# First chunk's key projections of the next sequence moved among the last down products

### Which function is being tuned?

```python
def reference(x, ...):                      # x: (32, 2048, 1024)
    m = token_mixer(x, ...)
    h = layer_norm(ALPHA * x + m, ln1_g, ln1_b)
    f = (jax.nn.silu(h @ w_gate) * (h @ w_up)) @ w_down      # hidden 2816
    return layer_norm(ALPHA * h + f, ln2_g, ln2_b)

def token_mixer(u, ...):
    z = u @ w_in                            # q, k, v of both mixers, and the gates
    qa, ka, va, qn, kc, vc, ksl, vsl, kw, vw, g_nsa, g_merge = split(z)
    # mixer A: window 128 with sinks, on rotated q and k
    oa = banded_attention(rope(qa), rope(ka), va, 128, sinks)
    # mixer B: compressed, selected and window branches
    kcmp = gelu((blocks(kc) + pe_k) @ w1_k + b1_k) @ w2_k
    vcmp = gelu((blocks(vc) + pe_v) @ w1_v + b1_v) @ w2_v
    o_cmp, p_cmp = compressed_attention(qn, kcmp, vcmp)      # plain q
    idx = select_blocks(p_cmp)
    o_slc = selected_attention(rope(qn), rope(ksl), vsl, idx)
    o_win = banded_attention(rope(qn), rope(kw), vw, 512, None)
    ob = gated sum of the three
    y = sig(gm0) * (oa @ w_proj_a) + sig(gm1) * (ob @ w_proj_b)
    return y @ w_out
```

### Which lines change?

The key projections of chunk 0 leave the prologue and join the projections among the down products; these are now 19 for 16 down products, so that three of the downs are followed by two. The loads of rotated queries, plain queries and keys that belong to this block are put, in the plan, behind the first compression product and the last down product. The key loads of chunk 0 wait for the previous sequence's last down product, and the compressed value products state their wait for the last gelu.

```diff
@@ half, rope_set @@
-            self.task("sp", ("ql", n), ("ql", n), 0.62, self.stored(n) + room, 1, 2.1)
+            self.task("sp", ("ql", n), ("ql", n), 0.62, self.stored(n) + room + self.later(), 1, 2.1)
+
+    def later(self):
+        return [("pe", ("c1", 0, 0)), ("pe", ("dn", 8, 1))] if self.block == -2 else []
...
             self.task("sp", ("qz", n), ("qz", n), 0.62, [("qd", self.z_of[n, h]) for h in range(2)] +
-                      self.query_score("c", k - 2, tc), 1, 2.1)
+                      self.query_score("c", k - 2, tc) + self.later(), 1, 2.1)
@@ comp_out @@
-            self.dense(("cva", g), 0.3)
+            self.dense(("cva", g), 0.3, [("h1", 1, 1)])
@@ overlap @@
         self.query_set(0, 3)
+        self.keys(0)
         for kv in range(2):
...
-        for x in downs:
+        for i, x in enumerate(downs):
             self.lane["D"].append(x)
-            item = early[0].item if early else None
-            while early and early[0].item == item:
-                self.lane["D"].append(early.pop(0))
+            for j in range(2 if i % 5 == 2 else 1):
+                item = early[0].item if early else None
+                while early and early[0].item == item:
+                    self.lane["D"].append(early.pop(0))
+        self.lane["D"] += early
@@ prologue @@
         for kv in range(2):
             for hc in range(2):
                 self.comp(kv, hc)
-        self.keys(0)
         for tt in range(4):
             self.value(tt)
@@ sp_rotated_load @@
+            if tc == 0 and sq > 0:
+                sp.wait_ge(s["p_dense"], s["p_dense"].at(sq - 1, self.last_down(sq - 1)))
@@ pe_item, cva @@
+            pe.wait_ge(s["v_h1"], s["v_h1"].at(sq, 1, 1))
```

### Where does the old version spend its time?

The page is one execution under the profiler, slowest core; times in us unless marked ns, Lnnn a source line. Parts: engine busy times, 40 slices in busy tenths (PEclk is TensorE's granted clock), DMA queues, the critical chain, the costliest instruction groups (busy, mean ns, idle before and its releaser), DMA issues.

```text
span 4275.1 us, 82506 instructions; the slowest of 8 cores (4253.8 to 4275.1 us)
## 1 busy us (share of the span) xinstructions
PE 4045.5 (95%) x27576; PEld 2048.3 (48%) x27576; DVE 1882.3 (44%) x4209; ACT 1628.2 (38%) x2117; POOL 1136.2 (27%) x1471
## 2 busy tenths in 40 slices
PE   5689999999989999999998999999999999999999
PEld 2345544444445554444445555444445555544444
DVE  3346644241545554333254564434234466442414
ACT  2456762101156675211126667420113566722010
POOL 2553322121244432100025443200013443310101
PEclk8899999999999999999999999999999999999999
DMA  9685436988555543543345554344244654244321
GB/s 170 157 204 158 133 76 155 165 180 189 161 142 164 151 126 95 165 123 99 107 149 158 156 141 120 114 158 119 89 128 130 181 155 134 79 144 158 103 75 69
DMA packets 385424, 585.74 MB, mean 137 GB/s; under 512 B 129364, under 2 KB 204372, under 8 KB 381560
## 3 DMA queue, kind: packets, MB, share of 16 engines
q1 hardware_dynamic: 358744, 513.65, 40.0%
q0 software_dynamic: 26272, 66.82, 10.2%
HBM read 519.99 MB, written 130.60 MB: 152 GB/s over the span
## 4 chain that ended last, share of the span: by engine, by line
PE 86%; DMA 6%; ACT 3%; issue 2%; SPq 2%; DVE 1%; POOL 0%; ACTq 0%; DVEq 0%; POOLq 0%
PE bpair L1706 45%; PE bpair L1754 14%; PE bpair L1865 5%; PE bpair L1732 5%; PE bpair L1740 5%; PE bpair L1842 4%; ACT pt L1891 3%; DMA query_rows<-ro 2%; PE bpair L1838 2%; PE bpair L1829 2%; PE bpair L1713 1%; PE bpair L1819 1%; DMA plain_rows<-zq 1%; DMA stB<-key_rows 1%; PE bpair L1747 1%
## 5 line engine op out<-in xcount | busy, mean ns | idle before, releaser
L1706 PE MATMUL bpair<-xT,wring 128*128 128x512 bf16 x9344 | 2134.6, 381 | 76.6 <-DVE t L2113 28.6
L1706 PEld LDWEIGHTS bpair<-xT,wring 128*128 128x128 bf16 x9344 | 905.9, 98 | 1149.9 <-issue 112.9
L1891 ACT ACTIVATE pt<-bpair 128x1024 bf16<-128x1024 f32 x1012 | 1005.5, 1027 | 406.4 <-PE bpair L1842 137.1
L1959 ACT ACTIVATE t<-bpair 128x512 f32<-128x512 f32 x352 | 210.6, 598 | 1305.1 <-PE bpair L1706 1305.1
L1754 PE MATMUL bpair<-Wd,actv 128*128 128x512 bf16 x2816 | 616.6, 379 | 0.9 <-DVE row L2054 0.9
L2085 DVE TENSOR_TENSOR actv<-t,bpair 128x512 bf16<-128x512 f32 x352 | 241.8, 687 | 835.2 <-PE bpair L1706 835.2
L1865 PEld LDWEIGHTS bpair<-V,pt 128*128 128x128 bf16 x7584 | 329.6, 98 | 220.8 <-issue 120.8
L1754 PEld LDWEIGHTS bpair<-Wd,actv 128*128 128x128 bf16 x2816 | 275.5, 98 | 333.4 <-issue 1.4
L1865 PE MATMUL bpair<-V,pt 128*128 128x65 bf16 x7584 | 376.7, 194 | 49.5 <-ACT pt L1891 45.7
L1333 POOL TENSOR_SCALAR sb_lnst<-sb_lnst 128x1 f32<-128x1 f32 x128 | 38.6, 302 | 1155.5 <-DVE sb_lnst L2064 1155.5
L2054 DVE SCALAR_TENSOR_TENSOR row<-row,bpair 128x512 f32<-128x512 f32 x256 | 175.1, 685 | 374.9 <-PE bpair L1754 266.1
(11 more groups left out here) (122 smaller groups left out, 3085.1 us busy)
## 6 DMA issues: line engine op xcount, KB each, us to landing
wring<-wblk_b SPq DMA_DIRECT2D x784, 256.0 KB, 3.0
wring<-wblk POOLq DMA_DIRECT2D x136, 256.0 KB, 6.7
row<-x SPq DMA_DIRECT2D x64, 512.0 KB, 4.1
h_rows<-row SPq DMA_DIRECT2D x64, 512.0 KB, 3.7
row<-h_rows SPq DMA_DIRECT2D x64, 512.0 KB, 3.6
out<-row SPq DMA_DIRECT2D x64, 512.0 KB, 2.8
stB<-key_rows SPq DMA_DIRECT2D x352, 64.0 KB, 2.9
wblk_b<-wring SPq DMA_DIRECT2D x79, 256.0 KB, 5.2
```

The source lines that it names most:

```text
L1706: i = t.matmul(bank, w[0][:, c, :], self.xT[:, tc, c, :], start=c == 0, stop=c == 7)
L1891: a.activation(out=self.pt[self.slot(sq, i, n, 3)][:], in_=self.pair[i % 2][:], func=AF.Exp, scale=0.125).then_inc(s["a_exp"].handle, s["a ...
L1959: a.activation(out=self.tslot(sq, tj)[:, tc, :], in_=self.bank[self.plan.bank["gu", p, hc, tc, 0]], func=AF.Silu).then_inc(s["a_silu"].han ...
```

### How long did it take before?

| what | before |
| --- | --- |
| time, median of 3 (lowest, highest) | 4288.91 us (4279.08, 4822.74) |
| profiled execution, time | 4276.18 us |
| its span on the slowest core | 4275.1 us |
| TensorE busy | 4045.5 us (95%) |
| TensorE share of the chain that ended last | 86% |
| first 66 us: TensorE busy, DMA share | 30.3 us, 0.99 |
| 66 to 128 us: TensorE busy, DMA share | 35.5 us, 0.88 |
| 1075 to 1166 us (down products): TensorE busy | 91.0 of 91 us |
| 1166 to 1201 us (seam to sequence 2): TensorE busy | 26.4 of 35 us |
| seam to sequence 3, waits of TensorE up to the first score | 1.80 + 2.99 + 0.97 + 1.18 us |
| seam to sequence 4, the same waits | 1.8 + 3.2 + 0.2 us |

### What was predicted before the run?

TensorE was taken to set the pace at the seams, busy through the last down products and idle only behind them. Gains of 14 + 8 = 22 us from 4288.9 us gave 4267 us, between 4244 and 4289.

### Did it help?

Run time stayed within half a per cent, down by 0.31%.

| what | before | after |
| --- | --- | --- |
| time, median of 19 | 4288.91 us | 4271.93 us |
| lowest time | 4274.5 us | 4261.57 us |
| median of 11 of these | 4279.08 us | 4266.73 us |
| profiled execution, time | 4276.18 us | 4266.23 us |
| its span, slowest core | 4275.1 us | 4265.2 us |

The ratio of after to before is 0.9969, with a 95% interval from 0.9958 to 0.9979: faster by 0.3%, some 13 us. The median of 11, the ratio and every median further down leave out the executions in which cores 0 to 3 or cores 4 to 7 ran at a lower clock than the others, and one of these is the profile of the experiment with the keys behind the last down product, whose means are therefore over cores 0 to 3 alone.

The account below looks back on a forecast made before the run.

Parts of the forecast that it names:

- The seams: Between sequences: four TensorE waits before the first score, 20.8 us over three seams; moving the keys gains 14 us.
- a third of what the score gains: At the three seams: first score 10 to 13 us sooner each, a third of it kept as 14 us gained.
- the sooner score: At the seams: the first score's own place is worth nothing by itself; only removed idle counts.
- The compression chain: Behind each seam: compression, gelu, compressed keys stays; TensorE must fill some 4 us with the next keys.
- The first sequence: Start, without downs: waits of 18.6 us for a rotation and 5.1 for staged keys; 8 us counted as gain.
- The way to slower: SyncE's queue crowded behind the first compression product: score 5 us later per seam, first sequence loses 10 us, 4305 us.
- The sum: Whole kernel: 14 us from seams plus 8 us from the first sequence, 22 us off 4288.9 us.

Follow-up runs that it names:

- control: The kernel before, unchanged, rerun on the same chip as the change and the kernel with only the query loads held back: ratio 1.0003 (0.9987 to 1.0019).
- the first pair of profiles: Original profiles of the kernel before and the changed kernel, not run together on one chip as a control: mean span 4265.4 us before, 4250.7 us after.
- the pair on one chip: The unchanged kernel before and the changed kernel, run on the same chip: mean span 4271.3 and 4249.7 us, ratios 1.0003 and 0.9956.

### Why the prediction came out right in its range, with one term wrong and one missing

The main cause. The kernel became 0.3% faster (ratio 0.9969, 0.9958 to 0.9979) because the key projections of each following sequence now run among the down products, so that their rotation, their stores and their reloads are over before attention starts. The first score then stands 19.8 us behind the first compression product instead of 33.6, and each of the three seams costs TensorE 6 to 7 us less: with control and change on one chip, the stretches between two sequences' first compression products fell from 1043.3 to 1036.2, from 1040.9 to 1034.9, and the last by 6.1 us after 5.2 us of moved products are taken off. That is 19.2 us of the 21.6 by which the mean core fell. With the keys moved and the query loads left alone the ratio was 0.9959 and the stretches were 1036.0 and 1035.0 us; with the loads held back and the keys left alone the first score stayed at 33.5 us.

The seams. It was said that the waits ahead of the first score held 20.8 us over three seams and that 14 us of gain would come of them, with the first score 10 to 13 us sooner. The mechanism was right, and the sizes were a little low: the score came 14 us sooner, and the seams gave 16.0 us in the first pair of profiles (5.7, 5.7 and 4.6) and 19.2 in the pair on one chip. The 14 us was called a third of what the score gains; a third of 30 to 39 us over three seams is 10 to 13, and 14 is two thirds of the 20.8 us of waits. As a count of removed idle time it was near: 10.4 and 12.6 us were measured in the two pairs. The rest, 5.6 and 6.6 us, is a term that the prediction did not have. TensorE's products took less time, since the clock was at its lower level for less of it (39 us of the control's three stretches, 23 us of the change's). That this came of the removed waits is argued: in the kernel before the same eight matmuls took 1.89 us behind one such wait and 3.57 behind another. It was right that the sooner score is not itself the gain: of the 14 us, 5.2 are products that moved to the other side of the cut.

The compression chain. It was said that the chain to the compressed keys would remain. It does, and it is now the limit: its last gelu product starts 15.7 us behind the compression (16.2 before), and the score that reads the compressed keys waits 1.04 us for ScalarE, a wait that the kernel before did not have. With the keys put just ahead of the compression, not among the downs, the waits for staged keys came back: 3.4 and 4.6 us at one seam, and each stretch 3.6 to 5.1 us longer than with the keys among the downs. That kernel was still at a ratio of 0.9964: with its query loads held back too, its first sequence was 9.1 us shorter than with the keys among the downs and the loads left alone. The key path is a store to memory and a load back; before the change the store took 5.53 us and the load behind it 3.04 us (the chain of waits, at 1191.71 and 1199.31 us). The Trainium skill, "DMA: Bandwidth & Descriptors", Anatomy of one DMA — SWDGE (gpsimd) path, puts a fixed cost of about 2.0 us on each transfer that the GpSimd path issues, most of it the receipt from the target memory; these transfers were issued by SyncE, and no run here splits their time that way.

The first sequence. This term failed: 8 us were counted from its waits of 18.6 us for a rotation and 5.1 us for staged keys, and it gave nothing in the first pair of profiles (1.4 us lost) and 2.3 us in the pair on one chip, both within the uncertainty of about 3 us. The wait for staged keys ahead of the first score went, but the long wait did not: it was 17.3 us after 18.6, with another cause. Before, VectorE stood behind GpSimd, which waited 17.5 us for a store of rotated queries; after, VectorE waited 17.7 us for the load of the rotation's tables. The first score did come 8.3 us sooner (119.4 against 127.7 us), but the moved keys alone did not do it: with the keys moved and the query loads left alone it stood at 126.0 us, as in the first profile of the kernel before, and with the loads held back alone at 123.7, 4.0 us sooner than the control. Of those 8.3 us 1.6 were left at the first branch projection (182.4 against 184.0 us). On core 0 TensorE was 6.5 us of work ahead at 128 us, lost 4.3 of them by 145 us, with waits for staged keys and a rotation, and waited 2.0 us longer for the second chunk's queries (13.4 against 11.4 us). The steps that failed were to count on moved keys for a wait that was set by a store of queries, without asking what would end it next, and to count a wait's shortening at its own place, without asking what the next chunk waits for. With the keys directly ahead of the compression and the loads held back, the rotation was waited for 0.5 to 1.0 us and the first branch projection came at 173.4 us (177.6 us with the loads held back alone, on the same cores and chip), so more time was there to be had.

The way to slower. It was feared that query loads, key loads and weights would crowd SyncE's queue behind the compression and delay the first score by 5 us at each seam. They are issued there, but no wait for them stands ahead of the first score of a seam. Weights were indeed waited for longer in the first 150 us, by 3.8 us (23.2 after 19.4), not 10. Held back alone, the query loads cost nothing either: ratio 0.9980 (0.9963 to 0.9997), with 5.2 of the 9.1 us in the first sequence. What they do beside moved keys stays open.

The sum. 14 + 8 = 22 us was forecast; the ratio makes it 13 us, and 17 us lie between the medians of 19 times. The mean core fell by 14.7 us in the first pair of profiles, 16.0 from the seams and -1.4 from the first sequence, and by 21.6 in the pair on one chip. So an undersized seam term and an oversized first term partly cancelled. That the forecast of 4267 us lies so near the measured times is luck in part: the 22 us were taken off 4288.9 us, and the kernel before had a median of 4279.08 us over 11 of its 19 times.

### What carries over to other kernels?

At a seam between two repetitions, look for products whose results need a long way (rotation, store, reload) before the first use, and put them among the work that keeps the matrix engine full before the seam; directly ahead of the seam's own chain is not early enough. Count the saving from the waits up to the first use and then follow it to the next wait on the same resource: where the transfers are the limit, as in this kernel's start-up stretch with a DMA share of 0.9, an earlier start was mostly waited away again. Follow a long wait back through all engines to the transfer that ends it, before and after: one of the same length can have another cause. Split a gain into idle time and the time of the products, as less waiting can also mean less time at the lower clock. Compare stretches between fixed moments with a control on the same chip, since a start-up stretch alone differed by 5 us between two profiles of one kernel.

### What was not expected of the hardware?

Moving five loads of each sequence in one queue, with every other engine's order unchanged, changed the time of the first 128 us by 4.0 us (first score 127.7 to 123.7 us) and hardly that of the later stretches (1.9, 1.2 and 0.7 us). The traces show where: TensorE's wait for a rotation in the first 150 us fell from 20.5 to 12.2 us on core 0, and GpSimd's wait for a store of rotated queries ahead of it from 17.7 to 9.4 us. That the loads had stood ahead of that store in SyncE's queue or among the transfers was argued only, and not shown.

The removed waits at the seams also came with less time at the lower of the clock's two levels: 15.7 us less over three stretches, and products that took 6.6 us less, beside 12.6 us of idle time.
